# Repeated constant products on TensorE in six waits of a three-layer transformer kernel

**Trace summary.** The page is one execution under the profiler, slowest core; times in us unless marked ns, Lnnn a source line. Parts: engine busy times, 40 slices in busy tenths (PEclk is TensorE's granted clock), DMA queues, the critical chain, the costliest instruction groups (busy, mean ns, idle before and its releaser), DMA issues.

```text
span 2060.3 us, 30308 instructions
## 1 busy us (share of the span) xinstructions
PE 1914.5 (93%) x12946; PEld 1749.8 (85%) x12946; DVE 1423.0 (69%) x1424; ACT 1168.0 (57%) x1310; POOL 76.5 (4%) x94
## 2 busy tenths in 40 slices
PE   6999998998998989998998999898789999999997
PEld 5989998997997979998997999796778888888785
DVE  4687548546555677637745555757679999999995
ACT  3553344544444554334644444465388888888883
POOL 0000013000000000013000000000000000000000
PEclk9999999998999999999998999999789999999998
DMA  8334374543554433356534555333269999999993
GB/s 307 121 116 149 128 255 164 205 143 143 186 183 144 159 144 133 131 179 237 213 139 150 184 184 184 139 117 122 111 256 376 377 377 377 372 380 372 374 396 131
DMA packets 64524, 440.87 MB, mean 214 GB/s; under 512 B 7372, under 2 KB 7372, under 8 KB 14592
## 3 DMA queue, kind: packets, MB, share of 16 engines
q1 hardware_dynamic: 55296, 399.63, 51.4%
q0 software_dynamic: 8096, 35.30, 4.7%
q10 hardware_dynamic: 992, 3.93, 0.5%
HBM read 428.61 MB, written 10.23 MB: 213 GB/s over the span
## 4 chain that ended last, share of the span: by engine, by line
PE 66%; DVE 21%; ACT 8%; issue 2%; POOL 1%; DMA 1%; DVEq 0%; ACTq 0%; POOLq 0%
PE psum L188 65%; DVE ring_low L202 6%; ACT hl L198 3%; DVE arena L212 3%; DVE ht L202 2%; DVE rounded L202 2%; DVE rounded L212 2%; PE psum L192 2%; DVE arena L202 1%; POOL arena L202 1%; ACT arena L198 1%; DVE hl L202 1%; ACT rounded L198 1%; ACT gn L198 1%; DVE resid L202 1%
## 5 line engine op out<-in xcount | busy, mean ns | idle before, releaser
L202 DVE TENSOR_TENSOR hl<-ring,hl 128x2048 fp32r<-128x2048 f32 (+1 forms) x190 | 433.7, 2286 | 316.7 <-ACT hl L198 316.3
L188 PE MATMUL psum<-ht,hl 128*128 128x256 f32 x4992 | 628.9, 287 | 7.5 <-DVE ht L202 7.5
L188 PEld LDWEIGHTS psum<-ht,hl 128*128 128x128 f32 x4992 | 614.6, 195 | 17.8 <-DVE ht L202 9.5
L198 ACT ACTIVATE hl<-ring 128x2048 fp32r<-128x2048 f32 (+1 forms) x286 | 536.4, 1895 | 116.9 <-PE psum L188 110.1
L198 ACT ACTIVATE arena<-psum 128x512 f32<-128x512 f32 (+5 forms) x232 | 120.9, 521 | 419.9 <-PE psum L188 395.3
L188 PE MATMUL psum<-hl,ax 128*128 128x512 f32 (+1 forms) x1608 | 351.9, 355 | 6.2 <-DVE ax L202 4.8
L188 PEld LDWEIGHTS psum<-hl,ax 128*128 128x128 f32 x1608 | 264.4, 191 | 47.5 <-DVE ax L202 5.5
L202 DVE TENSOR_TENSOR ring_low<-ring,hl 128x2048 fp32r<-128x2048 f32 x96 | 215.3, 2285 | 19.0 <-ACT hl L198 18.8
L188 PE MATMUL psum<-arena 128*128 128x128 f32 (+6 forms) x1520 | 190.1, 291 | 14.4 <-ACT arena L198 7.9
L188 PEld LDWEIGHTS psum<-arena 128*128 128x128 f32 (+2 forms) x1520 | 174.9, 180 | 25.1 <-ACT arena L198 8.7
L188 PE MATMUL psum<-hl,ht 128*128 128x256 f32 (+1 forms) x1056 | 138.4, 296 | 16.0 <-DVE ht L212 14.0
(11 more groups left out here) (121 smaller groups left out, 1890.1 us busy)
## 6 DMA issues: line engine op xcount, KB each, us to landing
ring<-W SPq DMA_DIRECT2D x284, 1024.0 KB, 5.1
arena<-W SPq DMA_DIRECT2D x48, 1024.0 KB, 7.8
ht_raw<-W SPq DMA_DIRECT2D x46, 1024.0 KB, 7.8
gate_d<-arena POOLq DMA_DIRECT2D x32, 256.0 KB, 3.8
arena<-gate_d POOLq DMA_DIRECT2D x8, 1024.0 KB, 9.3
gn<-GB POOLq DMA_DIRECT2D x10, 512.0 KB, 4.1
arena<-GB POOLq DMA_DIRECT2D x6, 512.0 KB, 5.1
ring<-W SPq DMA_DIRECT2D x4, 512.0 KB, 5.3
```

The costliest lines, as they stand in the source:

```text
L188: return Nothing() if self.e is None else self.e.matmul(o, a, b, start=start, stop=stop, skip_group_check=skip_group_check)
L198: return self.e.activation(o, a, f, bias=bias, scale=scale)
L202: return Nothing() if self.e is None else self.e.tensor_tensor(o, a, b, op)
```

**Old kernel.**

- time, median of 3 runs: 2058.34 us (2054.61 to 2059.95)
- span of the profiled execution: 2060.3 us
- TensorE products, weight loads: 1914.5 us (93%), 1749.8 us (85%) busy
- VectorE, ScalarE: 1423.0 us (69%), 1168.0 us (57%) busy
- chain that ended last: TensorE 66%, VectorE 21%, ScalarE 8%

**Task.**

```python
for l in range(2):
    h = rms_norm(x, ln_mix_pre[l])
    z = h @ w_in[l]
    ...                                  # four branches, gates from z
    merged = gates[:, :, 0] * (branches[0] @ w_branch[l, 0])
    for m in range(1, N_BRANCHES):
        merged = merged + gates[:, :, m] * (branches[m] @ w_branch[l, m])
    x = x + rms_norm(merged @ w_mix_out[l], ln_mix_post[l])

    h = rms_norm(x, ln_xa_pre[l])
    mn = rms_norm(mem, ln_mem[l])
    x = x + rms_norm(cross_attention(h, mn, xa_wq[l], xa_wkv[l], xa_wo[l]), ln_xa_post[l])

    h = rms_norm(x, ln_mlp_pre[l])
    x = x + rms_norm(jnp.square(jax.nn.relu(h @ mlp_w1[l])) @ mlp_w2[l], ln_mlp_post[l])
# second_block: norm, projection, three mixers, output projection, mixture of experts
```

**Modification.** A new helper, `warm(n)`, takes the next PSUM bank in turn and makes n products of the constant matrix of ones with 256 columns of the constants, both fp32. Nobody reads them. Twelve are made between the transposes of the two halves at the MLP norms, at layer 1's mix norm and at n1; fifteen are made behind the branches' products, ahead of the output projection, in each of the two layers.

```diff
+            def warm(n):
+                b = bank("warm")
+                for _ in range(n):
+                    pe.matmul(psum[:, b, 0:256], C("ones"), cst[:, 0:256], True, True)
+
-            def norm(xn, *name):
+            def norm(xn, *name, idle=0):
                 for t in range(2):
+                    if t and idle:
+                        warm(idle)
                     for j in range(2):
                         b = bank(*name, t, j)
...
-                norm(L.nmix.xn, "mix", l)
+                norm(L.nmix.xn, "mix", l, idle=12 * l)
...
+                warm(15)
                 tok_out(hTv, "mixout", l, between=lambda: norm(L.mem, "mem", l), ready=("merged", l))
...
-                norm(L.nxa.xn, "mlp", l)
+                norm(L.nxa.xn, "mlp", l, idle=12)
...
-            norm(b2.n1.xn, "n1")
+            norm(b2.n1.xn, "n1", idle=12)
```

**Estimate beforehand.** TensorE was taken to bound the kernel at the changed places, with its clock low behind the waits. Terms of 6.8 + 2.8 us at the norms and about 0.4 us a layer gave 10.4 us; 8.5 us kept: 2050 us, range 2045 to 2059.

**Outcome.** The edit saved 0.54% of the run time.

The change takes 2046.96 us (median of 6 runs, 2042.28 to 2050.15) against 2058.34 us (median of 6 runs, 2054.61 to 2061.9): the ratio is 0.9946 with a 95% interval of 0.9935 to 0.9957, 11.4 us by the medians.

What follows compares the result with a forecast made beforehand.

Steps and rivals of the forecast that it cites:

- the terms: At the four norms: projection at low clock loses 2.3, 1.1, 2.2 and 1.2 us, late transposes 0.7 us each; 9.6 us.
- Its term: Projection behind layer 0's MLP norm: about six products a us at low clock for 5.8 us, afterwards ten; 2.3 us lost.
- The step that failed there: At the MLP norm's gap between token halves: twelve products are 24 records of some 0.24 us, 5.7 us in 5.92.
- the sum of the forecast: Over the changed places: 9.6 us at the four norms, about 0.4 us a layer behind the branches' sum; 10.4 us.
- the sum of terms: The six changed places: norms 9.6 us, branches' sums about 0.4 us a layer, 10.4 us together.
- The sums are worth little, as forecast: Behind the branches' sum: VectorE hands over piece after piece, so the 7.06 us gap gives back only about 0.4 us a layer.
- The way to the slower side: At each norm: clock falls early in the new products, second transposes held back some 3 us; near 2065 us; slower 0.08.
- Two readings behind it: In waits on TensorE: the clock falls about 5 us after the last real product, whatever the transposes do.

Runs made afterwards that it cites:

- a second comparison: The whole change once more, unaltered, against the kernel before: 2047.45 us against 2058.66 us, ratio 0.9934 (0.9915 to 0.9952).

**Why the prediction was right, and where a step of it failed.**

The time was forecast as 2050 us, between 2045 and 2059 us; it came out at 2046.96 us, and at 2047.45 us in a second comparison. The upper end of that range was no change at all (2058.34 us before), so the range alone proves little. The reason that was given, the clock at which TensorE works behind the waits, is the one that the runs show.

**The main cause is TensorE's clock in the work right behind the waits.** The change fills six waits: between the two token halves at four norms, and behind the branches' products in two layers. Before, the granted clock fell to 0.50 (1.2 GHz) in each of them and was still low when the next products began. At the two MLP norms the projection's 192 records behind the wait took 25.82 and 25.89 us before and 23.30 us with the change, at the full clock. In the profiles the six waits and the work just behind them had 61 us at the half clock, with the change 10 us, and took 230.4 us before and 221.4 us after. With the same bank taken but no product made in it the kernel took 2058.17 us against 2058.86 us: it is the work on TensorE, not the order of the banks. A stretch in which the clock does not fall kept its length (layer 0's MLP behind its norm: 154.43 us in every profile).

**The norms carry the gain, as forecast, with the terms sized wrongly at the MLP norms.** There, 2.3 and 2.2 us were expected from the projection at full speed, and 0.7 us each from the second half's transposes ending sooner. The places gave 2.8 and 2.6 us, but divided otherwise. The projection gave 2.5 and 2.6 us. Its term was too small because the records that lie in a slice of one us were read as starts, six against ten a us; the starts are 4.7 and 8.3 (steps of 0.213 and 0.120 us), which gives 2.5 us for the 5.8 us at the low clock. An earlier start gave only 0.2 us at layer 0 (the projection starts 10.40 us after the first transposes, against 10.62 us) and nothing at layer 1 (10.61 against 10.63 us).

The step that failed there was that twelve products fit the gap. They occupy it for 5.35 us at the full clock, less than the 5.7 us estimated (0.22 us a record and not 0.24; that estimate also took the step between transposes as 0.13 us, where eight of them in 1.32 us have seven steps of 0.15). But the clock fell to half just behind the 2.17 us wait ahead of the first transposes, a fall that the sum of the forecast did not have. So the products took 6.35 and 6.59 us and held the second transposes back by 0.55 and 0.75 us. In four profiles with work added at the norms, the clock fell 2.0 to 3.4 us after TensorE stopped at seven of eight MLP norms, where that first wait is 2.17 us, and at none of the eight other norms, where it is 1.3 us, before the added work had ended. That the length of this wait is the reason was not tested by itself.

At the two other norms the clock was still full, the products left 0.8 us to spare, and the projection did start 0.7 us sooner. Layer 1's mix norm still gave only 0.5 us in the first profile, since the clock fell once more as the projection began, and 2.0 us in the second, where it did not; n1, the last layer's first norm, gave 1.7 us. The sum of the six places, 9.0 and 10.3 us in the two profiles, stands against 10.4 us in the sum of terms.

**The sums are worth little, as forecast.** VectorE hands the merged branches over in four pieces, and even at full clock TensorE waits 0.61, 0.54 and 0.30 us for the first three: 0.6 and 0.8 us were gained, where 0.4 us each were expected. Fifteen products took 6.63 us, less than the 7.2 us estimated, and ended ahead of the first piece. With the sums' products alone the kernel took 2056.65 us, 2.2 us below the 2058.86 us beside it; the interval of that ratio, 0.9983 to 1.0002, holds no change, too.

**The way to the slower side did not come.** It said that the clock would fall soon after the added products begin, whatever they do, and that they would then hold each second half back by some 3 us. The fall did come at both MLP norms, but the clock was back at full while the added products still ran (at about 466.5 us at layer 0's), so the delay was 0.55 and 0.75 us. Two readings behind it were wrong. The fall "about 5 us after the last real product" was that of one profile: in 18 waits without added work, in four profiles, the clock fell 2.0 to 5.1 us after TensorE stopped. And transposes do count: with unread transposes in place of the products the clock rose from 0.50 to full at about 466 us at layer 0's MLP norm, while TensorE had run nothing but transposes since 461.75 us. That kernel took 2055.40 us, not clearly less than before (ratio 0.9975 to 1.0008), so its profile shows what the clock does and its time shows no gain. The Trainium skill ("TensorE: Matmul & The Clock Gate", Part 4: PE-mode transpose) says that the full clock does not engage for transpose mode, as it "doesn't count as PE-busy the same way". This run disagrees for fp32 transposes with an identity, if they are that mode, which the trace does not name; the measurement decides.

**What stays open is the size beyond the six places.** The medians moved by 11.4 and 11.2 us, while the norms' products alone (2053.81 us) gave 5.1 us and the sums' alone 2.2 us. By the intervals of their ratios the two parts give 9.9 us together at most and the whole at least 8.9 us, so a gap between the parts and the whole is likely but not certain. In the profiles, part of it lies in the places: with the norms' products alone the sums' places took 71.3 us, 0.8 us longer than before, and n1 39.8 us against 38.7 us with the whole change. Another 2.3 to 3.5 us of the profiles of the change lie in the last 26 us, where sixteen equal records took 2.00 us at the full clock and 3.67 or 3.68 us in most other kernels' profiles. Where the clock falls there differs from profile to profile, also with the banks alone, which changes no time, and no run here tells a lasting effect from chance.

**What to carry to other kernels.**

A wait on TensorE costs more than its length when the clock falls in it and long work follows that TensorE alone sets: look for the granted clock in the slices behind the wait, and price it by the same products' rate at either level. Unread work in the wait buys that back if it brings the clock to full before the next work begins and if that work is bound by TensorE, not handed over in pieces. What runs past the end of the wait is paid out of the gain: here 0.55 and 0.75 us against some 2.5 us at each MLP norm. Size it by a measurement in place and at the clock that it will meet: here twelve products took 5.35 us at the full clock, and from 6.07 to 7.03 us where the clock was at half in part of their time.

**What the runs showed of the hardware that was not expected.**

Unread transposes restored the clock: at layer 0's MLP norm 36 of them took 5.52 us, the first part at 0.50, and the clock was back within them. The clock does not fall at a fixed time after the engine stops: in 18 waits without added work, in four profiles, it fell 2.0 to 5.1 us after the stop. A product of fp32 constants with 256 columns leaves two records, and 24 records occupied 5.35 us, 0.22 us each, although each record's own duration is 379 ns in the median:

```profile
L188 PE MATMUL psum<-cst x156: 377/379/634, 314.6 to 1298.3; 128*128 128x256 f32 x156
```

And one execution differs from another by where the clock falls in waits that nobody changed: the first 100 us of the kernel took from 95.2 to 100.7 us in seven profiles with the same instructions there.
